# Token rows scattered once into sorted order, and the down projection run one block late, in a two-layer mixture-of-experts trunk

## What was changed

After the routing, eight indirect DMAs of 128 rows each write the normalised token rows from SBUF to their sorted places in a new DRAM tensor `x_rows` (4.2 MB in each layer). `x_rows` is filled with zeros during the retention stage, 3.1 MB for each of its four heads. From the second block on, the rows of a block are loaded from `x_rows` with one DMA of 0.5 MB on the queue of the weights, and the pick matmuls and GpSimd's building of `PT` are gone from the loop; the first block of a layer is still picked. All four normalised row tiles stay in SBUF until the scatter has read them.

The down projection of a block runs at the end of the next block's turn, so that the order is gate (with the transposes of the hidden rows of the block before after its second chunk), up, the transposes of the next block's token rows, down of the block before. A last turn after the loop runs the last down projection. The down projection accumulates in the two banks of `AUX` that the pick used, and ScalarE alone copies the result out.

```diff
+        x_rows = nc.dram_tensor("x_rows", (Y_BLOCKS * P, D), F32, kind="Internal").ap()
...
-        SIL, HID, YS, XR = (sc(1024 * i, 1024) for i in range(4))
+        SIL, HID, YS, XR = sc(0, 1024), sc(1024, 1024), sc(2048, 1024), sc(4096, 1024)
...
+        def rows_load(sp, b, B, g):
+            sp.wait_ge(xt_T, g + 1)
+            sp.sem_inc(sp_held, 1)
+            sp.dma_start(XR, x_rows[ds(b * P + P, P), :]).then_inc(xr_in, 16)
+        def first_load(sp, layer, c0, base):
+            for i in range(8):
+                used = c0 + (i + 1)
+                if layer == 1 and i < RING:
                     used = c0 + 4
-                    if m == 1:
+                    if i == 1:
                         sp.wait_ge(out_free, 3)
-                    if m == 3:
+                    if i == 3:
                         sp.wait_ge(x_done, X_DONE[4])
-                load_chunk(sp, m % RING, src.rearrange("o e (k p) n -> p (o e k) n", p=P), 2, used)
-
-        def pick_tokens(pe, g, n):
+                expert_chunk(sp, layer, ["gate", "up"][i // 4], i % 4, 0, used)
+                if i == 5:
+                    sp.wait_ge(x_put, 16 * RH + 128 * (layer + 1))
+                    rows_load(sp, 0, base, base + layer)
+        def expert_load(sp, layer, c0, b, B, expert, before):
+            C = b * MOE_CHUNKS + (c0 - 4)
+            for i in range(8):
+                expert_chunk(sp, layer, ["gate", "up"][i // 4], i % 4, expert, C + (i + 1))
+                if i == 5:
+                    rows_load(sp, b, B, B + layer)
+            for i in range(4):
+                expert_chunk(sp, layer, "down", i, before, C + (8 + i + 1))
+        def last_load(sp, layer, c0, n, expert):
+            for i in range(4):
+                expert_chunk(sp, layer, "down", i, expert, n * MOE_CHUNKS + (c0 - 4) + (i + 1))
...
-        def expert_pe(pe, layer, c0, s0, b, B):
...
+        def expert_mms(pe, C, m, x_hi, x_lo, out2):
+            pe.wait_ge(raw_used, C + 5)
+            for n in range(2):
+                for k in range(2):
+                    kt = 2 * m + k
+                    at = k * 1024 + n * 512
+                    last = mm3(out2[:, n, :], x_hi[:, kt * P:(kt + 1) * P], x_lo[:, kt * P:(kt + 1) * P],
+                               WH[:, m, at:at + 512], WL[:, m, at:at + 512],
+                               first=(kt == 0), last=(kt == KD - 1))
+            last.then_inc(pe_steps, 4)
+        GATE_PS, UP_PS, DOWN_PS = ACC[:, 0:2, :], ACC[:, 2:4, :], AUX[:, 0:2, :]
+        def transpose_hidden(pe, B_done):
+            pe.wait_ge(hid_done, B_done + 1)
+            for k in range(KD):
+                last = nc.tensor.transpose(AUX[:, 2 + k // 4, (k % 4) * P:(k % 4 + 1) * P], HID[:, k * P:(k + 1) * P], ident)
+                if k % 4 == 3:
+                    last.then_inc(hid_T, 1)
+        def down(pe, C, B_done):
+            pe.wait_ge(y_out, B_done + 1)
+            for m in range(4):
+                if m == 0:
+                    pe.wait_ge(hid_lo, B_done * 2 + 1)
+                if m == 2:
+                    pe.wait_ge(hid_lo, B_done * 2 + 2)
+                expert_mms(pe, C + m, m, HTH, HTL, DOWN_PS)
+        def first_pe(pe, layer, c0, base):
+            g = base + layer
             pe.wait_ge(xt_hi, g + 1)
             pe.wait_ge(xt_lo, g + 1)
             for m in range(4):
-                mms(m, XTH, XTL, 0)
...
+                expert_mms(pe, c0 + m, m, XTH, XTL, GATE_PS)
+            for m in range(4):
+                expert_mms(pe, c0 + 4 + m, m, XTH, XTL, UP_PS)
+            pe.wait_ge(xr_in, base * 16 + 16)
             transpose_tokens(pe, g + 1)
-            pe.wait_ge(hid_lo, B * 2 + 1)
...
+        def expert_pe(pe, layer, c0, b, B):
+            g = B + layer
+            C = b * MOE_CHUNKS + (c0 - 4)
+            pe.wait_ge(xt_hi, g + 1)
+            pe.wait_ge(xt_lo, g + 1)
+            pe.wait_ge(act_g, B)
+            for m in range(4):
+                expert_mms(pe, C + m, m, XTH, XTL, GATE_PS)
+                if m == 1:
+                    transpose_hidden(pe, B - 1)
+            for m in range(4):
+                expert_mms(pe, C + 4 + m, m, XTH, XTL, UP_PS)
+            pe.wait_ge(hid_lo, B * 2)
+            pe.wait_ge(xr_in, B * 16 + 16)
+            transpose_tokens(pe, g + 1)
+            down(pe, C + 8, B - 1)
+        def last_pe(pe, layer, c0, n, N):
+            pe.wait_ge(xt_hi, N + (layer + 1))
+            pe.wait_ge(xt_lo, N + (layer + 1))
+            transpose_hidden(pe, N - 1)
+            down(pe, n * MOE_CHUNKS + (c0 - 4), N - 1)
...
-            act.activation(YS[:, 0:512], ACC[:, 2, :], ACT.Copy).then_inc(y_half_a, 1)
...
+            act.activation(YS, down_pair, ACT.Copy).then_inc(y_out, 1)
+        def y_out_pool(pool, b_last, B_done):
+            hold(pool, y_out, B_done + 2)
...
-        def expert_act(act, layer, n0, s0, b, B, first):
...
+        def hidden_hi(act, B_done):
+            for a in range(2):
+                act.wait_ge(hid_T, B_done * 2 + (a + 1))
+                act.activation(HTH[:, a * 512:(a + 1) * 512], AUX[:, 2 + a, :], ACT.Copy).then_inc(hid_hi, 1)
+        def hidden_lo(dve, B_done):
+            for a in range(2):
+                half = slice(a * 512, (a + 1) * 512)
+                dve.wait_ge(hid_hi, B_done * 2 + (a + 1))
+                dve.tensor_tensor(HTL[:, half], AUX[:, 2 + a, :], HTH[:, half].bitcast(F32), ALU.subtract).then_inc(hid_lo, 1)
+        def block_at(layer, n0, s0, b, j):
+            S = b * MOE_CHUNKS + (s0 - 4 + j)
+            return j % RING, b * 3 + (moe_arrived(layer, n0, j % RING) + j // RING), S
+        def block_hi(act, layer, n0, s0, b, j):
+            slot, arrived, S = block_at(layer, n0, s0, b, j)
+            split_hi(act, slot, slot, arrived, free_steps(S))
+        def block_lo(dve, layer, n0, s0, b, j):
+            slot, arrived, S = block_at(layer, n0, s0, b, j)
+            split_lo(dve, slot, slot, arrived, free_steps(S), S + 1)
+        def silu_gate(act, s_gate):
+            act.wait_ge(pe_steps, fin(s_gate))
             act.activation(SIL, gate_pair, ACT.Silu).then_inc(act_g, 1)
-            for m in range(7, 11):
...
+        def hidden(dve, s_up, B):
+            dve.wait_ge(pe_steps, fin(s_up))
             dve.wait_ge(act_g, B + 1)
             dve.tensor_tensor(HID, up_pair, SIL, ALU.mult).then_inc(hid_done, 1)
-            lo(10)
-            for a in range(2):
-                half = slice(a * 512, (a + 1) * 512)
-                dve.wait_ge(hid_hi, B * 2 + (a + 1))
-                dve.tensor_tensor(HTL[:, half], ACC[:, 2 + a, :], HTH[:, half].bitcast(F32), ALU.subtract).then_inc(hid_lo, 1)
+        def first_act(act, layer, n0, s0, base):
+            for j in range(8, 12):
+                block_hi(act, layer, n0, s0, 0, j)
+            act.wait_ge(x_put, 16 * RH + 128 * (layer + 1))
+            silu_gate(act, s0 + 3)
+            for j in range(3):
+                block_hi(act, layer, n0, s0, 1, j)
+            tokens_hi(act, base + layer + 1)
+        def expert_act(act, layer, n0, s0, b, B):
+            def hi(j):
+                block_hi(act, layer, n0, s0, b, j)
+            for j in range(3, 6):
+                hi(j)
+            hidden_hi(act, B - 1)
+            hi(6)
+            hi(7)
+            silu_gate(act, b * MOE_CHUNKS + (s0 - 4 + 3))
+            for j in range(8, 12):
+                hi(j)
+            tokens_hi(act, B + (layer + 1))
+            for j in range(3):
+                block_hi(act, layer, n0, s0, b + 1, j)
+            y_out_act(act, b * MOE_CHUNKS + (s0 - 4 + 11), B - 1)
+        def last_act(act, layer, n0, s0, n, N):
+            hidden_hi(act, N - 1)
+            block_hi(act, layer, n0, s0, n, 3)
+            y_out_act(act, n * MOE_CHUNKS + (s0 - 4 + 3), N - 1)
+        def first_dve(dve, layer, n0, s0, base):
+            for j in range(8, 12):
+                block_lo(dve, layer, n0, s0, 0, j)
+            for j in range(3):
+                block_lo(dve, layer, n0, s0, 1, j)
+            hidden(dve, s0 + 7, base)
+            tokens_lo(dve, base + layer + 1)
+        def expert_dve(dve, layer, n0, s0, b, B):
+            def lo(j):
+                block_lo(dve, layer, n0, s0, b, j)
+            for j in range(3, 6):
+                lo(j)
+            hidden_lo(dve, B - 1)
+            for j in range(6, 11):
+                lo(j)
+            hidden(dve, b * MOE_CHUNKS + (s0 - 4 + 7), B)
             lo(11)
             tokens_lo(dve, B + (layer + 1))
+            for j in range(3):
+                block_lo(dve, layer, n0, s0, b + 1, j)
+        def last_dve(dve, layer, n0, s0, n, N):
+            hidden_lo(dve, N - 1)
+            block_lo(dve, layer, n0, s0, n, 3)
...
-        def build_pick(pool, g, o):
-
-            st = o.step
-            hold(pool, picked, g * 2)
+        def put_rows(pool, layer):
+            hold(pool, dest_set, layer + 1)
             for t in range(TT):
```

(126 more changed lines are left out.)

67 lines of the change are left out of this document (21 added, 46 removed).

## The program it belongs to

```python
dest = padded_starts[sorted_e] + (jnp.arange(m) - starts[sorted_e])
buf_tok = jnp.zeros((rows,), jnp.int32).at[dest].set(flat_tok[order])
...
xb = t[buf_tok].reshape(n_blocks, ROUTE_BLOCK, dm)

def expert_block(args):
    xi, e = args
    hid = jax.nn.silu(xi @ w1[e]) * (xi @ w3[e])
    return hid @ w2[e]

yb = lax.map(expert_block, (xb, block_e)).reshape(rows, dm)
out = jnp.zeros((n_tok, dm), yb.dtype).at[buf_tok].add(yb * buf_w[:, None].astype(yb.dtype))
```

## Where the time went without the edit

| | before |
|---|---|
| time, median of 3 runs | 2450.46 us (2445.47 to 2450.59) |
| span of the profiled execution | 2443.0 us |
| PE busy | 2161.5 us (88%), 9984 matmuls |
| DVE busy | 1775.8 us (73%) |
| ACT busy | 1300.2 us (53%) |
| POOL busy | 732.0 us (30%) |
| DMA | 598.94 MB, mean 245 GB/s |
| stores to `y_rows`, one for each block | 35, 512.0 KB each |
| pick matmuls (L493) | 592, of which 560 in the blocks |

### One profiled run, no edit

One profiled execution on the slowest core, in us unless ns is written; L12 is line 12 of the kernel. 1 busy time (PEld: TensorE's weight loads), 2 busy tenths in 40 slices (PEclk: granted clock), 3 DMA queues, 4 the chain that ended last, 5 costly groups with the idle time before them and its releaser, 6 DMA issues.

```text
span 2443.0 us, 32699 instructions
## 1 busy us (share of the span) xinstructions
PE 2161.5 (88%) x9984; PEld 1747.7 (72%) x9984; DVE 1775.8 (73%) x1622; ACT 1300.2 (53%) x1270; POOL 732.0 (30%) x631
## 2 busy tenths in 40 slices
PE   1899999987999999999993986867799999999993
PEld 0768687766888888888883774646588888888882
DVE  5858686866888888888886425456687888888884
ACT  1232323243677776766763326264477767767772
POOL 2000000011545354453631000000164544545451
PEclk9999999996999999999996987877799999999996
DMA  8546474743898999989875200103389889998993
GB/s 304 190 159 226 149 264 138 249 139 123 321 352 330 353 328 338 354 326 358 324 289 183 104 26 18 61 17 131 119 323 357 328 334 354 328 356 325 337 353 136
DMA packets 188863, 598.94 MB, mean 245 GB/s; under 512 B 12000, under 2 KB 20256, under 8 KB 188816
## 3 DMA queue, kind: packets, MB, share of 16 engines
q1 hardware_dynamic: 173776, 551.58, 61.7%
q0 software_dynamic: 15040, 46.78, 5.3%
HBM read 573.62 MB, written 24.70 MB: 245 GB/s over the span
## 4 chain that ended last, share of the span: by engine, by line
PE 79%; DVE 10%; issue 5%; ACT 3%; DMA 2%; POOL 0%; DVEq 0%; ACTq 0%; POOLq 0%
PE acc L258 23%; PE acc L259 22%; PE acc L260 22%; PE aux L493 6%; DVE scratch L365 2%; PE aux L1348 1%; ACT w_raw L1246 1%; PE acc L696 1%; DVE small L1603 1%; DVE act_lo L628 1%; ACT act_hi L607 1%; PE aux L372 1%; PE aux L327 1%; DMA scratch<-y_rows,small 1%; DVE scratch L313 1%
## 5 line engine op out<-in xcount | busy, mean ns | idle before, releaser
L253 DVE TENSOR_TENSOR w_lo<-w_raw,w_hi 128x2048 fp32r<-128x2048 f32 x468 | 1075.1, 2310 | 227.7 <-ACT w_hi L246 209.5
L246 ACT ACTIVATE w_hi<-w_raw 128x2048 fp32r<-128x2048 f32 x468 | 893.0, 1917 | 396.0 <-PE acc L260 163.3
L258 PE MATMUL acc<-w_hi,act_hi 128*128 128x512 f32 (+1 forms) x2576 | 988.9, 384 | 24.3 <-DVE act_lo L628 8.5
L259 PE MATMUL acc<-w_lo,act_hi 128*128 128x512 f32 (+1 forms) x2576 | 978.9, 380 | 0.0
L260 PE MATMUL acc<-w_hi,act_lo 128*128 128x512 f32 (+1 forms) x2576 | 978.6, 380 | 0.0
L258 PEld LDWEIGHTS acc<-w_hi,act_hi 128*128 128x128 f32 x2576 | 487.7, 189 | 139.4 <-issue 40.1
L260 PEld LDWEIGHTS acc<-w_hi,act_lo 128*128 128x128 f32 x2576 | 487.1, 189 | 91.9
L259 PEld LDWEIGHTS acc<-w_lo,act_hi 128*128 128x128 f32 x2576 | 487.5, 189 | 87.7
L816 POOL TENSOR_SCALAR scratch<-table,scratch 128x128 f32<-128x128 f32 x140 | 157.1, 1122 | 571.5 <-PE aux L493 549.9
L818 POOL TENSOR_TENSOR pick<-scratch 128x128 fp32r<-128x128 f32 x140 | 231.0, 1650 | 25.7 <-POOL scratch L817 25.7
L817 POOL TENSOR_SCALAR scratch<-table,scratch 128x128 f32<-128x128 f32 x140 | 166.2, 1187 | 29.8 <-POOL scratch L816 29.8
(11 more groups left out here) (218 smaller groups left out, 1574.2 us busy)
## 6 DMA issues: line engine op xcount, KB each, us to landing
w_raw<-in_moe_w SPq DMA_DIRECT2D x420, 1024.0 KB, 5.6
w_raw<-in_ada_w SPq DMA_DIRECT2D x48, 1024.0 KB, 5.3
w_raw<-in_ret_w_in SPq DMA_DIRECT2D x24, 1024.0 KB, 5.2
y_rows<-scratch POOLq DMA_DIRECT2D x35, 512.0 KB, 6.1
w_raw<-in_kv_ada_w SPq DMA_DIRECT2D x8, 1024.0 KB, 5.3
w_raw<-in_ret_w_out SPq DMA_DIRECT2D x8, 1024.0 KB, 5.0
w_raw<-in_kv_w SPq DMA_DIRECT2D x8, 1024.0 KB, 6.4
scratch<-ada_rows POOLq DMA_DIRECT2D x11, 512.0 KB, 6.1
```

The costliest lines, as they stand in the source:

```text
L246: eng.activation(WH[:, wslot, :], RAW[:, rslot, :], ACT.Copy).then_inc(hi_done, 1)
L253: eng.tensor_tensor(WL[:, wslot, :], RAW[:, rslot, :], WH[:, wslot, :].bitcast(F32), ALU.subtract).then_inc(raw_used, 1)
L258: nc.tensor.matmul(out_ap, ah, wh, start=first, stop=False)
L259: nc.tensor.matmul(out_ap, ah, wl, start=False, stop=False)
```

## Measured

The kernel now needs 2.3% less time.

The changed kernel takes 2393.11 us (median of 4 runs, 2387.0 to 2399.39) against 2450.44 us for the kernel before on the same chip: a ratio of 0.9772, 95% interval [0.9758, 0.9786], 57 us faster. The profiled execution of the changed kernel is the slowest of its four, with a span of 2397.8 us, so the two profiles differ by 45.2 us and not by 57.

The account below looks back on a forecast made before the run. TensorE was taken to bound the expert stages. From 2450 us, 114 us gained (35 blocks x 3.25 us) came off and 18 us given back (layer ends, scatter, zeros) were added: 2354 us, range 2326 to 2402 us.

Parts of the forecast that it names:

- TensorE as the bound, and its floor: Expert stages: TensorE sets the time; weight matmuls of 32.93 us plus transposes of 1.82 us make 34.75 us a block.
- The stalls of the ring: Expert blocks: waits for weight loads add 0.5 us a block to TensorE's 34.75 us, forecast as 35.3 us.
- 35 blocks: Expert stages of both layers: a gain of 3.25 us in each of 35 blocks, 114 us in all.
- The start and end of a layer: Given back per layer: 5 us as the scatter holds the weight queue, 2.5 us before the last down projection.
- The zero fill: Retention stage: writing the zeros gives back 3 us.
- The way to a slower kernel: Expert stages: queues can't exceed 332 GB/s over a block, so 41.0 us a block and 2552 us; chance of slower 0.04.

## Review

### Why the prediction was right in direction and too high in gain

The prediction was 2354 us in a range of 2326 to 2402 us, and 2393.11 us lies near its upper end: 57 us gained where 96 were forecast. The upper end was said to have a block of 36.5 us and stalls at the start of each layer, which is close to what happened.

- **The main cause.** The change takes some 2.4 us from each steady turn of an expert block: 38.41 us became 35.95 us in layer 0, and 38.53 us became 36.14 us in layer 1. The 16 pick matmuls took 3.64 us of the old turn, but with the pick removed alone a block still took 37.2 us and the kernel 2401.0 us, since TensorE then stood for 4.27 us with only transposes to do between up and down. Only with the down projection run one block late does TensorE reach its floor: with the pick gone, down delayed and the row load cut to 8 rows, a block took 34.45 us in layer 1 (35.3 us in layer 0) and the kernel 2361.35 us. As a whole the change is only 8 us faster than the pick removed alone, which leaves the rows of the later blocks unpicked: the row loads, the scatter, the zero fill and the slower start of a layer, discussed below, take back most of what the delayed down projection gives.
- **TensorE as the bound, and its floor (right).** The prediction put the floor at 32.93 us of weight matmuls and 1.82 us of transposes, 34.75 us; the run with the short row load had a block of 34.45 us in layer 1, with TensorE busy for 500 of 500 us.
- **The stalls of the ring (the step that was mis-sized).** The prediction held that 416 GB/s, seen in a stretch of 4 us, could be had over a whole block, and set 0.5 us for stalls, 35.3 us a block. Measured against the floor of 34.45 us the stalls were 1.5 us in layer 0 and 1.7 us in layer 1. In fact the DMA share of the expert stages went from 0.91 at 341 GB/s to 1.00 at 377 to 379 GB/s, and the 0.5 MB row loads, which the change adds, are what no longer fits: without nearly all of their bytes the kernel was 32 us faster, with twice their bytes 25 us slower (2418.29 us). They cost about 0.7 us a block in layer 0 and 1.5 us in layer 1. The Trainium skill (DMA: Bandwidth & Descriptors, Bandwidth) has 425 GB/s for one 16 MB transfer of a core alone and 341 GB/s for a single one of 1 MB, both issued from GpSimd. The traces here, with weight loads of 1 MB issued from another queue and several in flight, lie between: up to 416 GB/s for 4 us, 377 to 387 GB/s over 500 us of the changed kernel and of the one with each row load made twice.
- **35 blocks (mis-counted).** The gain was multiplied by 35, but a layer's first turn has no down projection, its last has nothing else, and the turn behind the first still belongs to the slow start. The gain of a steady turn counts 16 times in layer 0 and 15 times in layer 1: 16 x 2.46 + 15 x 2.39 = 75 us in the profiles, where the prediction had 114 us. Of the 39 us between them, 4 x 3.25 = 13 us are the count and the rest is the size of the gain.
- **The start and end of a layer (right mechanism, too small).** The prediction gave back 2 x 5 us for the scatter and 2 x 2.5 us for the last down projection. Of the 39.4 and 35.9 us that the steady turns gained, layers 0 and 1 kept 27.9 and 25.7 us, so 11.5 and 10.3 us were given back. The scatter is some 8 and 5 us of that, by the run with one scatter of eight (2380.77 us, 12 us less). It was not so much the order of the queue: with the first row load issued two chunks later the stall moved on, and the 2389.87 us can't be told from the changed kernel's time. The rest is filling and draining: 3.69 us idle at the second turn even with one scatter, since VectorE still had a chunk, the multiplication of gate and up and the splitting of the next rows to do, and 4.93 us idle at the last turn, with the first down matmuls behind it at a granted clock of 0.50. These parts weren't separated further.
- **The zero fill (right mechanism, too small).** The prediction had 3 us. Without the fill the kernel took 2385.5 us, 8 us less but with overlapping intervals, and layer 0's experts began 4 to 7 us earlier than in the five runs with it; TensorE's waits for split weights in the retention stage fell from 9.2 to 2.7 us.
- **The way to a slower kernel.** It supposed that the expert stage can't pass its former mean of 332 GB/s. It did, with 377 to 379 GB/s over 500 us, so that mean was not what the engines could do at most. That it was low because the ring was full while TensorE picked and waited is an inference: before, ScalarE waited for weights to land for 27.4 us of 500 us of layer 0, and after the change for 130.1 us.

### What to carry to other kernels

Work that runs while another wait passes is worth less than its duration: look at what stands behind it in the chain, and take the wait away with it. Here 3.64 us of matmuls were worth 1.3 us until the wait was hidden too; then the block came to 34.45 us, 4.1 us below the 38.54 us that a block of the kernel before took in its chain of waits, as long as hardly anything was added to its loads. When a bound comes within some per cent of the next one, take the next one's rate from the longest stretch in which it was full, not from its best few microseconds, and count what the change itself adds to it. Count the steady turns of a pipelined loop, and price its first and last turns apart.

### What the runs showed of the hardware

- Full DMA engines don't have one rate. With all 16 at a share of 0.99 to 1.01 over 500 us, the expert stages moved between 371 and 387 GB/s, in different kernels and layers. In the records of single packets between 700 and 1200 us of the changed kernel, those of 4096 bytes on the weight queue took 159 ns in the median but 172.9 ns in the mean, as 3.6% of them took over 250 ns; with the doubled row load the mean was 170.7 ns, and with the row load cut to 8 rows, where the stage moved 371 GB/s, 174.5 ns. What makes the long ones wasn't tried.
- Adding 0.5 MB of loads to a block whose DMA engines were already at a share of 1.00 cost 0.57 us, less than the 1.4 us that its bytes would take at the rate of the stage.
- Zeros that GpSimd's queue writes in the background, 3.1 MB a time, are not free even where the DMA share is only 0.60 to 0.65 without them: they lengthened the retention stage by 4 to 7 us, and ScalarE waited for its weights for 147.4 us in place of 130.0 us.
